# Hybrid diffusion trunk on one core: overflow section placed behind the last scatter, first modulation pages in buffers of their own, norm turns among the modulation steps

## What was changed

- The first four pages (the bias and three modulation pages) get buffers outside the ring: three 8 KB stretches per partition of `area`, and one in `gates`. Pages keep their numbers, so the ring's first six slots take pages 4 to 9; the wait for a used page begins with page 10 instead of page 6. Their semaphores are those of four expert slots.
- GpSimd issues the large constant table and the layer's parameters after six modulation steps (`mod_used`) and after the first two powers of the norm, instead of at once.
- The two norm turns of layer 0 stand among the modulation steps on TensorE. The four copies of the modulation rows are shared by ACT and DVE, two each.
- At the end PE scatters before its overflow section; the DVE adds the scattered rows before its own. ACT and DVE read the count ahead of the last copy of `e_y`; the branch stays where the section is, which on the DVE is now between the adds and the final norm.

```diff
--- before.py
+++ after.py
@@ -133,6 +133,7 @@
             for u in range(DENSE_UNITS):
                 pages += [("gate", layer, u, 0), ("up", layer, u, 0), ("down", layer, u, 0)]
     n_pages = len(pages)
+    early = pages[0:4]
     page_at = {key: n for n, key in enumerate(pages)}
 
 
@@ -345,7 +346,11 @@
         loaded = [sem(f"page_loaded_{i}") for i in range(SLOTS)]
         ring_sem = {0: 3, 1: 4, 10: 5, 12: 0, 13: 1, 15: 2}
         moe_loaded = [loaded[ring_sem[i]] if i in ring_sem else sem(f"moe_loaded_{i}") for i in range(MOE_SLOTS)]
-        ring_loads = [len(range(ring_sem[i], n_pages, SLOTS)) if i in ring_sem else 0 for i in range(MOE_SLOTS)]
+        EARLY_SLOTS = (2, 3, 4, 5)
+        assert not set(EARLY_SLOTS) & set(ring_sem)
+        ring_loads = [len(range(ring_sem[i], n_pages, SLOTS)) - int(ring_sem[i] < len(early)) if i in ring_sem
+                      else int(i in EARLY_SLOTS) for i in range(MOE_SLOTS)]
+        early_loaded = [moe_loaded[i] for i in EARLY_SLOTS]
         moe_used = sem("moe_used")
         const_in, x_in, params_in, final_g_in = sem("const_in"), sem("x_in"), sem("params_in"), sem("final_g_in")
         const_set = sem("const_set")
@@ -416,12 +421,18 @@
             return page_at[key] % SLOTS
 
         def page(key):
+            if key in early:
+                k = early.index(key)
+                return area[:, PAGE * (k - 1):PAGE * k] if k else arena[:, at_gates:at_gates + PAGE]
             return ring[:, slot_of(key), :]
 
         def wait_page(eng, key):
 
             n = page_at[key]
-            eng.wait_ge(loaded[n % SLOTS], 16 * (n // SLOTS + 1))
+            if key in early:
+                eng.wait_ge(early_loaded[n], 16)
+            else:
+                eng.wait_ge(loaded[n % SLOTS], 16 * (n // SLOTS + 1 - int(n % SLOTS < len(early))))
 
         def wait_projected(eng, layer, i):
 
@@ -439,9 +450,9 @@
             base = run_sums[:, at:at + 1]
             return bass.AP(tensor=base.tensor, offset=base.offset, ap=[list(base.ap[0]), [block, P // block], *step])
 
-        def spill_if_any(eng):
-
-            return eng.If(eng.value_load(moe_most[:], min_val=0, max_val=NS * P + 32) > CAP)
+        def most_of_any(eng):
+
+            return eng.value_load(moe_most[:], min_val=0, max_val=NS * P + 32)
 
         def y_part(q, t):
 
@@ -514,9 +525,9 @@
                     sp.wait_ge(gu_done, FF * (i + 1))
 
             for n, key in enumerate(pages):
-                if n >= SLOTS:
+                if n >= SLOTS + len(early):
                     wait_used(pages[n - SLOTS])
-                sp.dma_start(target(key), source(key)).then_inc(loaded[n % SLOTS], 16)
+                sp.dma_start(target(key), source(key)).then_inc(early_loaded[n] if key in early else loaded[n % SLOTS], 16)
 
 
             gate_v = io["moe_w_gate"][0].rearrange("e (k p) n -> e p k n", p=P)
@@ -597,7 +608,7 @@
             sp.wait_ge(gu_done, DENSE_BLOCKS + TILE_AT[N_HALVES])
             sp.wait_ge(down_done, DENSE_BLOCKS - 1 + N_HALVES)
             sp.wait_ge(gathered_dve, 1)
-            with spill_if_any(sp):
+            with sp.If(most_of_any(sp) > CAP):
                 with sp.Fori(0, E) as e:
                     count = sp.value_load(moe_count[0:1, bass.ds(e, 1)], min_val=0, max_val=NS * P + 32)
                     with sp.If(count > CAP):
@@ -694,8 +705,9 @@
                 return g.tensor_tensor(x2, tc, td, ALU.add)
 
             load_gains(0)
+            rstd(0)
+            pool.wait_ge(mod_used, KT - 2)
             pool.dma_start(const[:, table:], io["constants"][:, table:]).then_inc(tables_in, 16)
-            rstd(0)
             load_params(0)
             pool.dma_start(router[:, :, 0:E], io["moe_router"][0].rearrange("(k p) e -> p k e", p=P)).then_inc(params_in, 16)
 
@@ -820,7 +832,7 @@
 
             def mod_turn(i):
 
-                pe.wait_ge(mod_rows, i + 1)
+                pe.wait_ge(mod_rows, i + 2)
                 for j in range(4):
                     ins = turn(ps[:, 7, P * j:P * j + P], mod_row[:, 0, P * j:P * j + P], ident)
                 ins.then_inc(mod_turned, 1)
@@ -1414,13 +1426,14 @@
                 pe.wait_ge(y_copied_dve, E + 1)
                 pe.wait_ge(sel_wT_ready, 1)
                 pe.wait_ge(hid_ready, DENSE_BLOCKS + TILE_AT[N_HALVES])
-                spill()
                 scatter(0)
                 scatter(1)
+                spill()
 
             def spill():
 
-                with spill_if_any(pe):
+                most = most_of_any(pe)
+                with pe.If(most > CAP):
                     pe.sem_inc(spill_down, 1)
                     pe.sem_inc(spill_gu, 1)
                     with pe.Fori(0, E) as e:
@@ -1447,12 +1460,13 @@
             pe.wait_ge(cond_ready, 1)
             for layer in range(L):
                 if layer == 0:
-                    mod_steps(0, 0, KT + 1)
+                    mod_steps(0, 0, 6)
+                    norm_turn(0, 0)
+                    mod_steps(0, 6, 7)
+                    norm_turn(0, 1)
+                    mod_steps(0, 7, KT + 1)
                     pe.wait_ge(const_in, 16)
                     mod_turn(0)
-                if layer == 0:
-                    norm_turn(0, 0)
-                    norm_turn(0, 1)
                 mixers_one(layer)
                 pe.wait_ge(pick_ready, 2 * 4)
                 mixers_two(layer)
@@ -1479,7 +1493,7 @@
 
                 act.wait_ge(mod_used, KT * (i + 1))
                 act.wait_ge(mod_bias_used, i + 1)
-                for q in range(4):
+                for q in range(2 if i == 0 else 0, 4):
                     gate = 2 * (i % 3) + q // 2 in (2, 5)
                     ins = a_.copy(mod_row[32 * q:32 * q + 2, int(gate), :], ps[32 * q:32 * q + 2, 7, :])
                 ins.then_inc(mod_rows, 1)
@@ -1687,10 +1701,11 @@
                         if n % 2 and n + 1 < N_HALVES:
                             act.wait_ge(gather_done, n // 2 + 2)
                             keep_gathered(0, n // 2 + 1)
+                    act.wait_ge(gathered_dve, E)
+                    most = most_of_any(act)
                     keep_y(E - 1)
 
-                    act.wait_ge(gathered_dve, 1)
-                    with spill_if_any(act):
+                    with act.If(most > CAP):
                         act.sem_inc(spill_silu, 1)
                         with act.Fori(0, E) as e:
                             count = act.value_load(moe_count[0:1, bass.ds(e, 1)], min_val=0, max_val=NS * P + 32)
@@ -1702,6 +1717,7 @@
                             with act.Else():
                                 act.wait_ge(spill_silu, e * SPILL_BLOCKS + 1)
                                 act.sem_inc(spill_silu, SPILL_BLOCKS)
+                        act.wait_ge(spill_added, 2 * NS + 1)
             norm_squares(2 * L, 0)
             norm_squares(2 * L, 1)
 
@@ -2012,6 +2028,12 @@
                 if layer == 0:
                     norm_rows(0, 0)
                     norm_rows(0, 1)
+                    dve.wait_ge(const_set, 1)
+                    dve.wait_ge(mod_used, KT)
+                    dve.wait_ge(mod_bias_used, 1)
+                    for q in range(2):
+                        ins = v.tensor_copy(mod_row[32 * q:32 * q + 2, 0, :], ps[32 * q:32 * q + 2, 7, :])
+                    ins.then_inc(mod_rows, 1)
                     gather_scale(0, 0)
                     norm_spread(0, 0)
                     norm_spread(0, 1)
@@ -2228,9 +2250,15 @@
                     dve.wait_ge(hidT_ready, TILE_AT[N_HALVES])
                     v.tensor_copy(sel_wT[:, 0:4, :].rearrange("p k n -> p (k n)"), ps[:, 0, :])
                     v.tensor_copy(sel_wT[:, 4:6, :].rearrange("p k n -> p (k n)"), ps[:, 1, 0:2 * P]).then_inc(sel_wT_ready, 1)
+                    most = most_of_any(dve)
                     keep_y(E - 1)
-
-                    with spill_if_any(dve):
+                    for s in range(NS):
+                        dve.wait_ge(scatter_done, s + 1)
+                        for half in range(2):
+                            bank = SCATTER_BANKS[s][2 * half]
+                            add_scattered(2 * layer + 2, s, half, ps[:, bank:bank + 2, 0:QUARTER])
+
+                    with dve.If(most > CAP):
                         v.memset(f_y, 0.0).then_inc(spill_added, 1)
                         dve.wait_ge(spill_added, 1)
                         dve.sem_inc(spill_hid, 1)
@@ -2260,11 +2288,6 @@
                         for s in range(NS):
                             v.tensor_tensor(x[:, s, :], x[:, s, :], row[:, s, :], ALU.add).then_inc(spill_added, 1)
                         dve.wait_ge(spill_added, 2 * NS + 1)
-                    for s in range(NS):
-                        dve.wait_ge(scatter_done, s + 1)
-                        for half in range(2):
-                            bank = SCATTER_BANKS[s][2 * half]
-                            add_scattered(2 * layer + 2, s, half, ps[:, bank:bank + 2, 0:QUARTER])
 
```

## What the kernel has to compute

```python
D_MODEL, SEQ, DEC_SEQ, DEPTH = 1024, 128, 128, 2
D_FF, N_EXPERTS, TOP_K, D_FF_EXPERT = 2816, 8, 2, 3584

def modulation(cond, w_mod, b_mod):                 # w_mod: (1024, 6 * 1024) per layer
    m = (jax.nn.silu(cond) @ w_mod + b_mod).reshape(-1, 1, 6 * D_MODEL)
    return jnp.split(m, 6, axis=-1)

def swiglu(h, wg, wu, wd):
    return (jax.nn.silu(h @ wg) * (h @ wu)) @ wd

def moe_swiglu(h, router, wg, wu, wd):
    top_v, top_i = lax.top_k((h @ router).astype(jnp.float32), TOP_K)
    w = jax.nn.softmax(top_v, axis=-1)
    gate = jnp.sum(jax.nn.one_hot(top_i, N_EXPERTS) * w[..., None], axis=-2)
    y = jnp.zeros_like(h)
    for e in range(N_EXPERTS):
        y = y + gate[..., e:e + 1] * swiglu(h, wg[e], wu[e], wd[e])
    return y

def trunk_layer(x, mod, g1, g2, lp, ffn, ctx):
    sh1, sc1, gt1, sh2, sc2, gt2 = mod
    mix, new_ctx = token_mixer(rmsnorm(x, g1) * (1 + sc1) + sh1, lp, ctx)   # starts with h @ w_in
    x = x + gt1 * mix
    x = x + gt2 * ffn(rmsnorm(x, g2) * (1 + sc2) + sh2)
    return x, new_ctx
# after both layers: a final rmsnorm of x
```

## Where the time went without the edit

| | |
|---|---|
| time, median of 3 runs | 1574.21 us (1571.68 to 1580.55) |
| profiled execution | 1575.83 us, span 1573.8 us |
| PE busy (weight load apart) | 1469.0 us, 93% (804.0 us) |
| DVE, ACT, POOL busy | 299.8, 160.7, 123.6 us |
| DMA | 490.19 MB, mean 311 GB/s |
| mean granted clock of TensorE | 0.97 |

### Profiler output for the unedited kernel

The page is one execution under the profiler, slowest core; times in us unless marked ns, Lnnn a source line. Parts: engine busy times, 40 slices in busy tenths (PEclk is TensorE's granted clock), DMA queues, the critical chain, the costliest instruction groups (busy, mean ns, idle before and its releaser), DMA issues.

```text
span 1573.8 us, 30855 instructions
## 1 busy us (share of the span) xinstructions
PE 1469.0 (93%) x14068; PEld 804.0 (51%) x14069; DVE 299.8 (19%) x652; ACT 160.7 (10%) x374; POOL 123.6 (8%) x206
## 2 busy tenths in 40 slices
PE   4999899999999998999999998999999878999995
PEld 0877447777778774454543443334434322333443
DVE  0256421000012565131110000101100000110132
ACT  1222231000012223210000000000000000000000
POOL 6031203000000310010000000000000000000100
PEclk7999899999999988999999998999999999999997
DMA  9647936444425466679999999999999999999991
GB/s 336 204 157 285 388 128 208 145 159 161 160 80 188 164 238 214 243 311 408 405 416 416 404 417 405 416 416 407 416 416 406 415 417 404 417 416 415 416 375 65
DMA packets 120930, 490.19 MB, mean 311 GB/s; under 512 B 10422, under 2 KB 56150, under 8 KB 114646
## 3 DMA queue, kind: packets, MB, share of 16 engines
q1 hardware_dynamic: 113436, 469.32, 76.4%
q0 software_dynamic: 7360, 18.85, 3.4%
HBM read 477.87 MB, written 10.26 MB: 310 GB/s over the span
## 4 chain that ended last, share of the span: by engine, by line
PE 71%; DMA 18%; DVE 5%; SPq 3%; ACT 2%; issue 1%; POOL 0%; DVEq 0%; POOLq 0%
PE ps L1355 21%; DMA arena<-in_moe_w_up 16%; PE ps L1393 14%; PE ps L1208 9%; PE ps L870 7%; PE ps L1216 4%; PE ps L1174 4%; SPq L552 3%; PE ps L818 3%; DMA arena<-in_w_mod 1%; PE ps L852 1%; PE ps L1188 1%; PE ps L1196 1%; DVE o_scratch L1809 1%; PE ps L917 1%
## 5 line engine op out<-in xcount | busy, mean ns | idle before, releaser
L1355 PE MATMUL ps<-arena,scratch 128*32 128x448 f32 x5632 | 550.2, 548 | 39.7 <-DMA arena<-in_moe_w_up 27.9
L1355 PEld LDWEIGHTS ps<-arena,scratch 128*32 128x32 f32 x5632 | 184.7, 111 | 398.3 <-issue 323.5
L1393 PE MATMUL ps<-arena,scratch 128*32 128x256 f32 x4928 | 271.3, 379 | 2.1 <-DMA arena<-in_moe_w_down 2.1
L1393 PEld LDWEIGHTS ps<-arena,scratch 128*32 128x32 f32 x4928 | 158.2, 110 | 114.3 <-DMA arena<-in_moe_w_down 5.3
L870 PE MATMUL ps<-arena,hT 128*128 128x256 f32 (+1 forms) x704 | 153.5, 376 | 0.0
L2131 DVE TENSOR_TENSOR scratch<-scratch,ps 128x448 f32<-128x448 f32 x44 | 27.3, 621 | 605.6 <-ACT scratch L1684 605.6
L1208 PE MATMUL ps<-hT,arena 128*128 128x256 f32 x640 | 141.1, 379 | 0.0
L870 PEld LDWEIGHTS ps<-arena,hT 128*128 128x128 f32 x704 | 130.6, 190 | 17.8 <-issue 1.1
L1208 PEld LDWEIGHTS ps<-hT,arena 128*128 128x128 f32 x640 | 121.6, 190 | 24.2 <-issue 8.6
L1684 ACT ACTIVATE scratch<-ps 128x448 f32<-128x448 f32 x44 | 24.0, 545 | 615.5 <-PE ps L1355 615.5
L818 PE MATMUL ps<-arena 128*32 128x512 f32 x384 | 56.6, 694 | 9.6 <-DMA arena<-in_w_mod 9.6
(11 more groups left out here) (385 smaller groups left out, 841.6 us busy)
## 6 DMA issues: line engine op xcount, KB each, us to landing
arena<-in_moe_w_gate SPq DMA_DIRECT2D x128, 896.0 KB, 24.6
arena<-in_moe_w_up SPq DMA_DIRECT2D x128, 896.0 KB, 24.5
arena<-in_moe_w_down SPq DMA_DIRECT2D x128, 896.0 KB, 24.1
arena<-in_w_mod SPq DMA_DIRECT2D x48, 1024.0 KB, 6.7
arena<-in_w_in SPq DMA_DIRECT2D x20, 1024.0 KB, 6.7
arena<-in_ffn_w_gate SPq DMA_DIRECT2D x11, 1024.0 KB, 5.3
arena<-in_ffn_w_up SPq DMA_DIRECT2D x11, 1024.0 KB, 8.0
arena<-in_ffn_w_down SPq DMA_DIRECT2D x11, 1024.0 KB
```

Of the source, the lines that this page charges most:

```text
L1355: ins = mm(ps[32 * g:32 * g + 32, 2 * t + w, 0:GW], e_h[:, kt, 32 * t:32 * t + 32], moe_slot((kind, n, kt))[:, GW * g:GW * g + GW], start= ...
L1393: ins = mm(y_part(q, t), e_hidT[n % 2][:, t, 32 * r:32 * r + 32], moe_slot(("down", n, j))[:, QUARTER * i:QUARTER * i + QUARTER], start=(n ...
```

## Forecast, written ahead of the run

The prediction took the start to be bound by loading the first eight modulation pages, with the DMA engines full. Head about 9 us plus end 2 us gave 11 us, 1574 - 11 = 1563 us, range 1557 to 1570 us.

## On the chip

The kernel now needs 0.66% less time.

| | before | changed |
|---|---|---|
| median of the runs | 1573.80 us (13 runs, 1569.57 to 1580.55) | 1561.99 us (13 runs, 1558.52 to 1569.13) |
| ratio | | 0.9934, 95% interval 0.9918 to 0.9950 |
| profiled execution, span | 1575.83, 1573.8 us | 1561.19, 1559.3 us |
| granted clock, mean | 0.97 | 0.981 |

The ratio says 10.4 us less (7.9 to 12.9).

What follows compares the result with a forecast made beforehand.

Steps and rivals of the forecast that it cites:

- 9 + 2: Whole kernel: about 9 us gained at the head plus 2 us counted at the end, 11 us in sum.
- The DMA engines are full at the start: Loading of the first modulation pages: engines full at 364 to 383 GB/s, so queueing all pages at once adds no bandwidth.
- 5.5 us earlier for the last page: Start: with about 2 MB leaving later, the last modulation page lands at about 29 us instead of 34.5.
- another 3.5 us by copies and turns: Start: two copies moved to the DVE save 1.2 us; about 2.3 of 4.46 us of norm turns disappear into waits.
- the keeping: From the start to the kernel's end: the head's gain of about 9 us should pass to the end.
- The parts of the start add up: Start: last page 5.5 us earlier, copies 1.2 us and norm turns about 2.3 us make a head of about 9 us.
- The gain passes through the expert stage: Long expert stage, DMA-bound at 407 GB/s: its first loads start on the layer before's progress, so it moves as a whole.
- The branch on the DVE takes back 2 to 3 us of PE's 4.6: End: PE's 4.61 us idle goes, the DVE's jump before the final norm costs 2 to 3 us, 2 us counted gained.
- The way to slower: Start and end: queued pages delay x and conditioning, and the DVE jump costs over 4.61 us; 1577 us, slower 0.04.

## Afterwards

### Why the forecast of 1563 us came out, and which of its steps were wrong

The kernel went from 1573.8 to 1562.0 us (ratio 0.9934, 0.9918 to 0.9950). The forecast came out in part by luck. The main cause is two gains, in the traces of about the same size. At the end, PE no longer stands for 4.6 us between the last copy of the experts' result and the scatter: from the last expert matmul to the end of the span it takes 17.0 instead of 22.4 us, 5.4 us less, and the end part alone gave 5.0 us less (1.7 to 8.5) in the times. At the start, the constant table and the parameters, 2 MB, no longer travel ahead of the last modulation page: at the short turns behind the fourth projection page the kernel is 5.6 us ahead. The start part alone gave 3.1 us less (0.2 to 6.1) in the times. 5.6 + 5.4 = 11.0 us agrees with the 10.4 us of the ratio; the two times measured alone add up to 8.1 us, with intervals that hold both. The sum forecast was 11 as well, but as 9 + 2, and both terms were wrong, in opposite directions.

- *The DMA engines are full at the start, so what counts is the traffic ahead of the last page: right.* With the loads issued early again and all else of the start part kept, that point came at 72.98 us, before at 73.23, changed at 67.59. With the first four pages back in the ring it came at 68.12 us, and in a kernel with the buffers and the same start it came at 68.11: queueing ten pages instead of six shows no gain. The Trainium skill, "DMA: Bandwidth & Descriptors", section on queues, rings and completion order, says that an engine takes its queues in turn, packet by packet. No run here shows the single turns; the sums fit it: the GpSimd queue moved 3.13 MB by the last page's landing although modulation pages were queued in the other, and 1.14 MB by 29.7 us once its loads were issued later.
- *5.5 us earlier for the last page, another 3.5 us by copies and turns, all of it kept: the first figures were near, the keeping was the wrong step.* The last modulation step ended 4.9 us earlier (31.6 for 36.5 us), the copies took 0.9 us less, and the road from them to the projection 2.6 us less (2.98 for 5.60): the first projection matmul started 8.4 us earlier (36.07 for 44.49 us). Then 2.8 us were lost within four pages. Two things stood in the way, and the forecast had neither. The first is the clock. Before, the norm turns ran directly ahead of the projection, and its 128 matmuls took 27.86 us. With the turns among the steps TensorE stood still for 1.65 and 2.21 us ahead of it, the granted clock was 0.72 from 36 to 42 us, and in three other kernels with the turns moved and the loads late the same matmuls took 29.55 us, 1.7 us more, without waiting for a page. With late loads alone, and the turns where they were, they took 27.79 us. So the loss goes with the moved turns or the shared copies; no run parts these two. The second is the next page. In the changed kernel's own trace the second `w_in` page landed only at 42.23 us. TensorE waited 0.85 us for it after 5.36 us of slow matmuls; at the 3.60 us that they took before, it would have waited from 39.7 us on. There it was the page that set the time, and the slow clock only filled the wait.
- *The parts of the start add up: wrong.* Late loads alone brought 2.9 us at the short turns (70.31 us), copies, turns and buffers without late loads 0.25 us, all together 5.6 us. While the pages come late, a shorter road behind them leads to the next wait for a page: with the loads early, TensorE stood still for 2.41 us until the first `w_in` page was there. And with late loads alone the norm turns took 5.84 us, before 4.46, at a granted clock of 0.59.
- *The gain passes through the expert stage, which is bound by DMA: right as far as shown.* From the first expert matmul to the last the profiled executions took 863.6 us before and 864.7 us changed, though one began at 687.8 and the other at 677.6 us. But the 14.5 us between the two profiled spans are not all the change's: 6.4 us arose in layer 1 where before ran 14 us at 0.54 of the clock and the changed kernel at 1.00, and of the lead 1.9 us went again before the experts and 1.0 in them. The start part alone showed the opposite, a stretch of its own at 138 to 160 us with a granted clock of 0.71 and 0.65 that before didn't have. The runs of the changed kernel alone lie 10.6 us apart, the fastest at the highest mean clock (0.982 to 0.985) and the slowest at the lowest (0.974).
- *The branch on the DVE takes back 2 to 3 us of PE's 4.6: wrong, this is the mis-sized term.* It took 0.67 us (a gap of 0.70 for 0.03). The estimate took a part of PE's 4.61 us for read and jump and carried it to another engine; with the read put behind the adds, read and jump cost the DVE 1.56 us together, a third of PE's. The Trainium skill, "Advanced Engine Details and Errata", section on control flow timing, gives about 108 ns for a compare-and-branch; the chain shows 0.07 us on the sequencer and then 0.53 us in which nothing recorded ran, so the trace disagrees if one takes that figure for the whole cost.
- *Not forecast: the scatter itself got faster.* Its first half takes 1.62 instead of 2.99 us, 1.37 us less, because without the pause it runs at 2.4 GHz (granted 1.00, before 0.52). 4.57 + 1.37 - 0.67 = 5.3 us, the 5.4 us of the end but for 0.1.
- *The way to slower, x and the conditioning delayed by ten queued pages, didn't come about.* x was there for ACT at 17.81 us (before 18.24) and the conditioning at 10.23 us (before 10.45).

### What to carry to other kernels

When a start is bound by DMA, count bytes up to every page that the fast engine will need, not to the first one: loads moved behind one wait can stand in front of the next. A pause removed ahead of TensorE work can be worth more than its length, as at the end here (4.57 us of pause and 1.37 us of faster scatter). The reverse holds too: work moved from behind a wait into it leaves pauses where it stood, and what comes next may start at the lower clock, as the projection did here. Take the price of a read or jump from a row of the engine that does it. Two errors of 3.4 us in opposite directions (9 for 5.6 us, 2 for 5.4) made this forecast look better than it was: check each term at a common instruction in the two traces, not the total. And before a difference of half a microsecond between two traces is given a cause, look at a third: the same start came 0.5 us apart in two kernels (67.59 and 68.11 us).

### What the runs showed of the hardware

- TensorE fell to its lower clock in the middle of work without a gap in the records. From 125 to 153 us the kernel with the start part alone shows PE busy for 28.00 of 28.00 us (the ends of matmuls are modelled), yet the granted clock was 1.00 up to 138 us and 0.71 in the mean from there on; before, over the same work, it stayed at 1.00. Such stretches come in one execution and not in another of nearly the same program; the costliest seen here took 6.4 us. What starts them wasn't found.
- Reading a count from memory into a register cost the DVE 0.89 us and the branch over the untaken section 0.67 us. The same pair held PE for 4.43 to 4.61 us in three traces.
- Two copies of 2 x 512 on the DVE took 0.69 us each (1.38 us for two) beside 0.58 us each on ACT, so sharing four copies saved 0.9 us (to 33.09 from 31.65 us), and not the 1.2 us that half of ACT's four would be.
